# A two-layer hybrid decoder trunk: one attention step instead of two between the filler products

## The chip, the cores and the metric

The kernel runs on the 8 cores of one Trainium2 chip. Each core computes one batch element of the eight, with its own copy of every weight, and nothing is exchanged between the cores. The metric is the device time in microseconds of the slowest core. Three runs of the kernel before took 2191.11, 2236.44 and 2409.27 us; the median is 2236.44 us.

## The reference, cut to what matters

Each of two layers has a mixing and a channel part. The mixing part makes one projection of the normed input, runs two attentions on it, and joins them with gates. The first attention looks back over a window of 128 positions, the second over blocks of 256: each query takes the three best fully past blocks and its own block, causally.

```python
def hybrid_layer(x, c, positions, ...):
    h = adaln(rms_norm(x, g_mix), sh1, sc1)
    proj = h @ w_in
    q_a, k_a, v_a, q_b, k_b, v_b, gate_a, gate_b = jnp.split(proj, IN_OFFSETS, axis=-1)
    ...
    y_a = swa_attention(q_a, k_a, v_a, sinks) @ w_o_swa
    y_b = moba_attention(q_b, k_b, v_b) @ w_o_moba
    mixed = jax.nn.sigmoid(gate_a) * y_a + jax.nn.sigmoid(gate_b) * y_b
    x = x + gt1[:, None, :] * (mixed @ w_out)
    h = adaln(rms_norm(x, g_mlp), sh2, sc2)
    u = jnp.square(jax.nn.relu(h @ w_up))
    x = x + gt2[:, None, :] * (u @ w_down)
```

The model width is 1024, the sequence 2048, the head width 64; each attention has 8 query heads, and the channel part is 4096 wide.

## The kernel before, in words

**One plan, five engines.** `make_plan` writes a flat list of items. Each engine's block walks this list in order and issues what concerns it, so the order of the items is the order of every engine's queue. Semaphores carry the data dependences. Nothing reorders the work at run time between two items of one engine.

**Stages.** The sequence is cut in four slices s = 0 to 3 of 512 positions. A layer first projects and norms all queries and keys, then runs the attention for the four slices one after the other, then the rest of the mixing and the channel part. The change touches the attention part alone, which in the first layer goes from about 278 to 626 us of the span and in the second from about 1333 to 1675 us.

**Steps.** An attention step is one key chunk of 128 positions for two heads. On TensorE it has a score part (`att_qk`: matmuls of 64 rows for each of the two heads, lines 786, 796 and 800; line 796 adds the block bias in slices 2 and 3) and a value part (`att_pv`, line 822: eight matmuls of 65 columns, with the exponentiated scores as the weights). Between them ScalarE exponentiates both heads at once (line 969), and for some chunks VectorE multiplies by a mask (line 1126 in the window kind, line 1130 in the block kind).

**Groups.** `groups(s)` (line 344) makes the list of a slice: four groups of kind `sw` with the one or two chunks of a window, one for every 128 queries, and then for each of four pairs of heads p the block kind `mb` with 4s + 4 chunks, taken two at a time. The chunks of an `sw` group, and all chunks of one p, add up in one accumulator (banks 4 and 5 of PSUM).

**The loop around them.** For every group the loop at lines 416 to 441 emits, in this order: the score parts of this group; the masks of the group before; a share of the filler; `emit_tr`, four transposes of the last finished accumulator (line 832), if there is one; and the value parts of the group before (`emit_pv`). When a group ends an accumulator, VectorE divides it out (`att_ev`: lines 1139 and 1141 or line 1146, and then line 1152) and frees the banks; the transpose and the first value matmul of the next accumulator both wait for that. Score tiles alternate between bank pairs (0, 1) and (2, 3), so the score part of step n waits for the exponent of step n - 2. The exponentiated tiles have four buffers.

**The filler.** The filler is other matmul work of the same layer, cut in pieces that count 8, 4, 3 or 1 units; 8 units are eight matmuls of 512 columns. Slice 0 has the value projections (`v_fill`, 15 pieces of 8), slice 1 the gate and output projections of slice 0 (`mix_fill`, alternating pieces of 8 and 4) with the block selection of slices 2 and 3 in between (`gb_fill`), slices 2 and 3 the pieces of `out_fill` (8 of 8) and then of `mix_fill`. They are taken until the units done reach the share that the group index asks for:

```python
early = s > 0 and gi < 2
...
want = total * (gi + 1) / len(gs)
while alive and done < want and not (early and gi == 0):
```

The totals are 120, 196, 250 and 256 units. The first group of slices 1 to 3 takes none. What is left at the end of a slice is emitted there. The filler uses banks 6 and 7 and its results leave by VectorE or ScalarE.

Of the kernel before, what the change touches and what calls it, by code (L numbers as in the profile page):

```python
# [122 lines left out]
def make_plan():  # L123
# [87 lines left out]
    for l in range(L):  # L211
# [132 lines left out]
        def groups(s):  # L344
            out = []
            for tq in range(4):
                i = s * 4 + tq
                ch = [i - 1, i] if i > 0 else [i]
                out.append(dict(kind='sw', steps=[dict(c=c, tq=tq, first=c == ch[0], last=c == ch[-1], q0=0,
                                                       diag=c == i) for c in ch]))  # L350
            for p in range(4):
                nch = 4 * s + 4
                for g in range(nch // 2):
                    out.append(dict(kind='mb', steps=[dict(c=j, p=p, first=j == 0, last=j == nch - 1,
                                                           q0=max(j - 4 * s, 0) * 128, diag=j >= 4 * s,
                                                           bias=s >= 2 and j < 4 * s + 2)
                                                      for j in (2 * g, 2 * g + 1)]))
            return out

        def emit_qk(g, s):  # L360
# [49 lines left out]
        prev = turn = None  # L410
        for s in range(4):
            gs = groups(s)
            fill, total = fillers(s)
            done = 0
# [98 lines left out]
        for idx in range(16):  # L513
            g, s = idx // 4, idx % 4
# [908 lines left out]
```

## Time and profile before

| what | value |
|---|---|
| median of three runs | 2236.44 us |
| the profiled execution's own time | 2205.1 us |
| its span on the slowest core | 2203.4 us |
| TensorE busy | 1987.8 us, 90% |
| VectorE busy | 1052.3 us, 48% |
| ScalarE busy | 823.0 us, 37% |
| GpSimd busy | 632.8 us, 29% |
| granted TensorE clock, mean of that core | 0.978 |
| share of TensorE in the chain that ended last | 74% |

The span is that of the slowest of eight cores; the others lie between 2182.1 and 2195.9 us. A busy time counts the union of an engine's instructions. The end of a matmul in the profile is modelled, and two matmuls that follow each other overlap in it, so the distance between the starts of two matmuls tells what one costs the engine, and its duration doesn't. The profiled execution lies 1.4% below the median of the three runs.

### The profile page before, as it was taken

Reading aid. Unit: us, or ns where it says so; the run is one execution under the profiler, and the core shown is the slowest. Engines: PE = TensorE matmul, PEld = TensorE weight load, DVE = VectorE, ACT = ScalarE, POOL = GpSimd, SP = SyncE. Lnnn points to the kernel's source line nnn. Section 1 sums busy time; section 2 is a strip of 40 time slices with the busy share of each in tenths; the row PEclk is TensorE's granted clock in tenths of the full one; section 3 lists DMA queues with packets and bytes.
Section 4 is the critical chain, followed back from the end, with each engine's and each line's share of the span. In section 5 each row is a group of like instructions: output and inputs, shape, how many; then the busy total and the mean of one; then the engine's idle time right before and its main releaser. Section 6 shows DMA issues by size and latency. Waiting matters only on the chain.

```text
span 2203.4 us, 42371 instructions; the slowest of 8 cores (2182.1 to 2203.4 us)
## 1 busy us (share of the span) xinstructions
PE 1987.8 (90%) x13132; PEld 953.7 (43%) x13132; DVE 1052.3 (48%) x1916; ACT 823.0 (37%) x1249; POOL 632.8 (29%) x621
## 2 busy tenths in 40 slices
PE   0577799899999999899998898899999999999997
PEld 0233354444444444344443335444444444444443
DVE  1477666434255334334456886643424644444443
ACT  1344345465654111111234544556565511111110
POOL 1244300101023444344434441010102333333334
PEclk9898999999999999999999999999999999999999
DMA  9864280201016444644492017010101421212112
GB/s 176 199 73 78 20 135 1 49 1 40 2 53 126 68 77 67 63 68 75 89 115 87 11 29 123 14 49 2 40 2 50 114 44 34 43 35 42 36 67 87
DMA packets 40370, 136.94 MB, mean 62 GB/s; under 512 B 8292, under 2 KB 8420, under 8 KB 32996
## 3 DMA queue, kind: packets, MB, share of 16 engines
q0 software_dynamic: 21872, 85.11, 25.1%
q1 hardware_dynamic: 18292, 49.13, 7.6%
q8 instruction: 124, 2.03, 0.4%
q14 instruction: 82, 0.67, 0.1%
HBM read 202.00 MB, written 17.32 MB: 100 GB/s over the span
## 4 chain that ended last, share of the span: by engine, by line
PE 74%; DVE 9%; DMA 7%; issue 5%; ACT 2%; another core or an unknown queue 1%; DVEq 0%; POOL 0%; SPq 0%; ACTq 0%; POOLq 0%
PE PS L890 19%; PE PS L882 19%; PE PS L856 10%; PE PS L864 5%; PE PS L873 4%; PE PS L822 4%; PE PS L800 3%; PE PS L750 3%; PE PS L796 2%; PE PS L768 2%; DMA SB<-x 2%; DVE PS L1086 2%; DVE SB L1079 1%; DVE SB L1089 1%
## 5 line engine op out<-in xcount | busy, mean ns | idle before, releaser
L1278 POOL TENSOR_TENSOR SB<-SB 128x512 f32<-128x512 f32 x320 | 407.2, 1274 | 1107.3 <-DVE SB L1208 1014.6
L882 PE MATMUL PS<-SB 128*128 128x512 bf16 x2048 | 485.4, 381 | 5.5 <-DVE SB L1072 5.3
L890 PE MATMUL PS<-SB 128*128 128x512 bf16 x2048 | 482.0, 379 | 0.6 <-DVE SB L1214 0.3
L980 ACT ACTIVATE SB<-PS 128x512 f32<-128x512 f32 x256 | 152.5, 597 | 685.3 <-PE PS L882 683.5
L969 ACT ACTIVATE SB<-PS 128x1024 bf16<-128x1024 f32 (+3 forms) x382 | 329.4, 914 | 169.3 <-PE PS L800 106.5
L1214 DVE SCALAR_TENSOR_TENSOR SB<-PS,SB 128x512 bf16<-128x512 f32 x256 | 177.0, 691 | 410.2 <-ACT SB L980 408.5
L1208 DVE TENSOR_TENSOR SB<-PS,SB 128x512 f32<-128x512 f32 x320 | 220.8, 691 | 180.9 <-PE PS L890 110.9
L890 PEld LDWEIGHTS PS<-SB 128*128 128x128 bf16 x2048 | 200.0, 98 | 243.4 <-issue 3.7
L882 PEld LDWEIGHTS PS<-SB 128*128 128x128 bf16 x2048 | 197.1, 98 | 236.9 <-issue 9.8
L856 PE MATMUL PS<-SB 128*128 128x512 bf16 x1024 | 242.1, 379 | 8.6 <-DVE SB L1198 6.1
L750 PE MATMUL PS<-SB 128*128 128x512 bf16 x832 | 209.8, 398 | 25.1 <-DVE SB L1079 22.3
L1198 DVE SCALAR_TENSOR_TENSOR SB<-SB,PS 128x512 f32<-128x512 f32 x128 | 87.7, 685 | 274.5 <-PE PS L864 264.2
L1270 POOL TENSOR_TENSOR SB<-SB 128x512 f32<-128x512 bf16 x104 | 121.3, 1168 | 194.9 <-DVE SB L1079 181.3
L856 PEld LDWEIGHTS PS<-SB 128*128 128x128 bf16 x1024 | 96.4, 98 | 131.5 <-issue 22.2
L975 ACT ACTIVATE SB<-PS 128x512 f32<-128x512 f32 x128 | 76.3, 596 | 178.1 <-PE PS L856 162.0
L750 PEld LDWEIGHTS PS<-SB 128*128 128x128 bf16 x832 | 80.6, 101 | 133.1 <-issue 59.4
L864 PE MATMUL PS<-SB 128*128 128x512 bf16 x512 | 132.2, 381 | 0.2
L873 PE MATMUL PS<-SB 128*128 128x512 bf16 x512 | 123.8, 395 | 8.3 <-DVE SB L1208 5.3
L822 PEld LDWEIGHTS PS<-SB 128*128 128x128 bf16 x2672 | 105.1, 97 | 49.5 <-issue 19.6
L822 PE MATMUL PS<-SB 128*128 128x65 bf16 x2672 | 115.9, 193 | 10.4 <-DVE SB L1130 6.1
L946 ACT ACTIVATE SB<-PS 128x512 bf16<-128x512 f32 x104 | 62.0, 596 | 169.2 <-PE PS L750 159.1
L1079 DVE SCALAR_TENSOR_TENSOR SB<-PS,SB 128x512 bf16<-128x512 f32 x104 | 77.5, 746 | 81.8 <-ACT SB L952 81.5
(99 smaller groups left out, 1620.6 us busy)
## 6 DMA issues: line engine op xcount, KB each, us to landing
SB<-x SPq DMA_DIRECT2D x32, 512.0 KB, 15.3
SB<-w_up POOLq DMA_DIRECT2D x16, 1024.0 KB, 9.1
SB<-w_down POOLq DMA_DIRECT2D x16, 1024.0 KB, 9.5
SB<-w_ada POOLq DMA_DIRECT2D x48, 256.0 KB, 4.2
SB<-w_kvq POOLq DMA_DIRECT2D x8, 1024.0 KB, 38.2
SB<-w_ada POOLq DMA_DIRECT2D x16, 512.0 KB, 7.5
SB<-w_gate POOLq DMA_DIRECT2D x8, 1024.0 KB, 9.9
xsp<-SB SPq DMA_DIRECT2D x16, 512.0 KB, 4.8
```

The source lines that it names most:

```text
L750: ins = e.matmul(ps(it.t.b, 512), w[:, k, it.p * 128:it.p * 128 + 128], h[:, k], start=k == 0, stop=k == 7)
L822: ins = e.matmul(ps(4 + b, 260)[:, j * 65:(j + 1) * 65], p_[:, b, j * 128:(j + 1) * 128], V[:, c, hd], start=s_['first'] and j == 0, stop= ...
L856: ins = e.matmul(ps(it.t.b, 512), w[:, k, jc:jc + 128], h[:, k], start=k == 0, stop=k == 7)
L864: ins = e.matmul(ps(it.t.b, 512), w[:, k, it.j * 128:(it.j + 1) * 128], A[:, 4 * it.gi + k], start=k == 0, stop=k == 3)
L873: ins = e.matmul(ps(it.t.b, 512), m[:, k, it.tq * 128:(it.tq + 1) * 128], w[:, k], start=k == 0, stop=k == 7)
L882: ins = e.matmul(ps(it.t.b, 512), w[:, k, fc:fc + 128], h[:, k], start=k == 0, stop=k == 7)
L890: ins = e.matmul(ps(it.t.b, 512), u[:, f, it.tq * 128:(it.tq + 1) * 128], w[:, f], start=f == 0, stop=f == 7)
L969: e.activation(out=Pb(s_['n'])[:, :, q0:512], in_=ps(s_['t'].b, 2, 512)[:, :, q0:512], func=AF.Exp, scale=SCALE).then_inc(sem['pexp'], 1)
L980: e.activation(out=sqb(it.n), in_=ps(it.t.b, 512), func=AF.Square).then_inc(sem['sqd'], 1)
L1208: e.tensor_tensor(out=yt(it.n), in0=ps(it.t.b, 512), in1=G[:, it.hf * 512:(it.hf + 1) * 512], op=ALU.mult).then_inc(sem['ytmp'], 1)
L1214: e.scalar_tensor_tensor(out=ub(it.ub)[:, it.f], in0=ps(it.t.b, 512), scalar=0.0, in1=sqb(it.n), op0=ALU.is_gt, op1=ALU.mult).then_inc(sem ...
L1278: e.tensor_tensor(out=xh, in0=xh, in1=yt(it.n), op=ALU.add).then_inc(sem['xadd'], 1)
```

## The change

The block attention's chunks are no longer taken in pairs: every chunk is a group of its own. The four `sw` groups of a slice stay as they are. As the number of groups of a slice, `len(gs)`, is also the divisor of the filler's share, the filler is dealt out differently over all groups of the slice, the `sw` groups too.

```diff
             for p in range(4):
                 nch = 4 * s + 4
-                for g in range(nch // 2):
+                for g in range(nch):
                     out.append(dict(kind='mb', steps=[dict(c=j, p=p, first=j == 0, last=j == nch - 1,
                                                            q0=max(j - 4 * s, 0) * 128, diag=j >= 4 * s,
                                                            bias=s >= 2 and j < 4 * s + 2)
-                                                      for j in (2 * g, 2 * g + 1)]))
+                                                      for j in (g,)]))
             return out
```

## Rows read from the trace of the kernel before

**Rows 1.** The page's head and its first part.

```profile
span 2203.4 us, 42371 instructions; the slowest of 8 cores (2182.1 to 2203.4 us)
```

**Rows 2.** Groups by line: shapes, xcount | busy us, mean ns | idle before, releasers.

```profile
L969 ACT ACTIVATE SB<-PS 128x1024 bf16<-128x1024 f32 (+3 forms) x382 | 329.4, 914 | 169.3 <-PE PS L800 106.5 <-PE PS L786 59.8
...
L822 PE MATMUL PS<-SB 128*128 128x65 bf16 x2672 | 115.9, 193 | 10.4 <-DVE SB L1130 6.1 <-issue 1.6 <-DVE SB L1126 1.3
...
L800 PE MATMUL PS<-SB 64*128 64x512 bf16 (+3 forms) x640 | 103.9, 346 | 3.2 <-ACT SB L969 2.4
...
L786 PE MATMUL PS<-SB 64*128 64x512 bf16 x124 | 19.7, 381 | 4.3 <-ACT SB L969 2.3 <-DVE SB L1089 1.5
```

**Rows 3.** TensorE's waits, whole span: who for whom, us in total, times, longest.

```profile
PE PS L822 <- DVE SB L1130: 6.1, 5, 1.5
...
PE PS L832 <- DVE SB L1152: 4.7, 10, 0.7
PE PS L796 <- ACT SB L969: 4.2, 14, 0.4
...
PE PS L800 <- ACT SB L969: 2.4, 6, 0.5
```

**Rows 4.** Timeline of TensorE, end of slice 3, layer 0: start us, us, instruction, xcount.

```profile
611.06 0.65 PE L822 MATMUL PS<-SB 128*128 128x65 bf16 x16
611.64 0.39 PE L796 MATMUL PS<-SB 64*128 64x512 bf16 x2
...
612.09 0.38 PE L796 MATMUL PS<-SB 64*128 64x512 bf16 x2
612.30 0.38 PE L800 MATMUL PS<-SB 64*128 64x512 bf16 x2
612.62 1.04 PE L864 MATMUL PS<-SB 128*128 128x512 bf16 x4
613.49 0.66 PE L822 MATMUL PS<-SB 128*128 128x65 bf16 x16
```

**Rows 5.** Timeline of TensorE, start of slice 3: a value part ahead of filler.

```profile
501.01 0.59 PE L822 MATMUL PS<-SB 128*128 128x65 bf16 x14
501.44 1.03 PE L864 MATMUL PS<-SB 128*128 128x512 bf16 x4
```

**Rows 6.** Timeline of TensorE, late in slice 3: a group that waits for ScalarE.

```profile
605.94 0.67 PE L822 MATMUL PS<-SB 128*128 128x65 bf16 x16
607.00 0.39 PE L796 MATMUL PS<-SB 64*128 64x512 bf16 x2 [0.40 <-ACT SB L969]
...
607.92 0.39 PE L796 MATMUL PS<-SB 64*128 64x512 bf16 x2 [0.31 <-ACT SB L969]
```

**Rows 7.** Busy us in a stretch of window groups and in the blocks of slice 3.

```profile
284.00:297.00 13.00, 12.48 (x140) 7.76 (x138) 10.21 (x22) 6.41 (x7) 0.00 (x0) 1.00 1.01 159
520.00:619.00 99.00, 96.20 (x956) 48.22 (x952) 28.69 (x59) 66.55 (x80) 6.08 (x5) 1.00 0.01 2
```

The columns are the stretch, its length, the busy time of TensorE's matmuls, its weight loads, VectorE, ScalarE and GpSimd with their counts, TensorE's granted clock, the DMA share and GB/s.

**Rows 8.** Timeline of all engines, window groups of slice 0, layer 0.

```profile
286.70 1.28 DVE L1126 TENSOR_TENSOR SB<-SB 128x1024 bf16<-128x1024 bf16 x2
...
287.59 0.95 PE L822 MATMUL PS<-SB 128*128 128x65 bf16 x16
287.90 0.68 DVE L1114 CAST SB<-PS 128x512 bf16<-128x512 f32 x1
...
288.47 0.67 PE L786 MATMUL PS<-SB 64*128 64x512 bf16 x4
...
289.19 1.95 PE L773 MATMUL PS<-SB 128*128 128x128 bf16 x32
...
289.64 0.69 DVE L1152 TENSOR_TENSOR SB<-PS,SB 128x512 bf16<-128x512 f32 x1 [0.17 <-DVE SB L1141]
290.25 1.28 DVE L1126 TENSOR_TENSOR SB<-SB 128x1024 bf16<-128x1024 bf16 x2
290.97 0.39 PE L832 MATMUL PS<-SB 128*128 128x128 bf16 x4
```

## The prediction

> **What bounds the kernel now.** The page's head and first part come first: the span is 2203.4 us [rows 1], and TensorE is busy for 90% of it, so a gain must take idle time or dead time from TensorE, and whatever makes TensorE stand makes the kernel longer. The groups by line give the size of what is touched: line 800 has 640 matmuls, two for every block step, so there are 320 block steps in the two layers, and 382 exponents in all [rows 2]. The waits by pair then say what TensorE loses now. For the score tiles of the block steps it waits 4.2 + 2.4 = 6.6 us, 20 times, for ScalarE's exponent; for the masks of the block kind 6.1 us; for the divided accumulator, ahead of the transposes, 4.7 us [rows 3]. These are small. A stretch of 99 us inside the blocks of slice 3 shows TensorE at 96.20 us and ScalarE at 66.55 [rows 7]: ScalarE has room, so halving a group can win only the bunching of two exponents, not a bound. Last, the timeline shows what the sum of busy times hides, the distance between the starts of neighbouring matmuls. That view decides the case.
>
> **Change of kind of matmul.** The change makes 160 block groups into 320. No instruction is added, and no DMA moves past another of its queue in a way that matters, but TensorE goes round "scores, filler, values" 160 times more. Within filler the distance is 0.87 / 4 = 0.217 us, and from filler to the value part nothing is added (612.62 to 613.49) [rows 4]. Between scores and filler it is not so: two pairs of score matmuls start 0.45 us apart (611.64 to 612.09), thus 0.22 a pair, but from the last pair to the filler it is 0.32 (612.30 to 612.62): 0.10 us is added. Ahead of the scores it is the same: 14 value matmuls take 0.43 us when filler follows, 0.031 each [rows 5], so 16 should take 0.49, but they take 0.58 when scores follow [rows 4]: 0.09 to 0.10 added. Neither is in the list of waits, since a matmul's modelled end covers the gap. One round costs 0.195 us, and 160 more cost 160 x 0.195 = **+31.2 us**. A group without filler goes from scores straight to values, which also crosses both borders, so it is no cheaper. Nothing covers this: it is TensorE's own time in stretches where TensorE sets the pace.
>
> The Trainium skill (TensorEngine Tiling (Array Packing), Key Properties) says that a change of tiling mode, unlike a change of tile, drains TensorE; the score matmuls are of 64 rows and all others of 128, so this rule speaks against the change. The trace agrees in kind, with 0.10 us at each border. How large a drain would be at most is a rival below.
>
> **Waits that go.** With two steps in a group, the second score tile waits for the last exponent of the group before. In [rows 6] scores could start at 605.94 + 0.58 = 606.52 and start at 607.00, a loss of 0.48 where the idle column says 0.40. With one step the exponent of step n has the filler of two groups before step n + 2 needs its banks, and the value part of n, which stands ahead of that, needs it anyway: these waits go. They are 6.6 us, and each hides up to 0.38 - 0.21 = 0.17 more (duration less distance of a score matmul [rows 4]): 6.6 + 20 x 0.17 = 10.0, and I add 2 for delays too short to be listed: **-12 us**. The bounds are -6.6 and -15. What is late next is the exponent at the value part. From the end of scores n to values n lie two shares of filler, the values of n - 1 (0.29 to 0.39) and the scores of n + 1 (0.3 to 0.5, or 0.9 to 1.0 with the bias): without any filler in both, 0.7 to 1.4 us against some 1.2 (my estimate) for an exponent, 0.914 on average with the narrow ones in it [rows 2], and its hand-overs. By the loop's rule two empty groups in a row come three times per layer, in slice 3 where the bias lengthens the scores: about 0.
>
> **The filler moves out of the window groups.** This comes with the divisor. Counting pieces against the wanted share, the first four groups of slices 0 to 3 take 40, 47, 40 and 32 units before and 24, 23, 24 and 16 after; the groups number 12, 20, 28, 36 before and 20, 36, 52, 68 after. A window group occupies VectorE a long time: mask to mask is 290.25 - 286.70 = 3.55 us with one evacuation of 0.68 in it [rows 8], so 2.87 without filler plus 0.085 for each unit. TensorE needs without filler about 0.53 (scores) + 0.58 (values) + 0.25 (transposes) = 1.35, plus 0.217 for each unit. At the average share of a group before (10, 9.8, 8.9, 7.1) TensorE lacks 0.2, 0.2, 0.35 and 0.6 us against VectorE; after (6, 5.4, 4.8, 3.8) it lacks 0.7, 0.8, 0.9 and 1.0. The difference is 2.2 us per window group summed over the slices; three of the four groups feel it, as the first starts on an idle VectorE: 2.2 x 3 x 2 layers = **+13 us**. Bounds: 0, if VectorE's backlog is always covered, and +25, if every one of the some 7 empty window groups per layer stands for the whole 1.86 us from the end of the values to the end of the division (288.47 to 290.33 [rows 8]). The filler that left runs later, in blocks that TensorE already bounds, so it gives nothing back there. The head start is worth most in slice 0.
>
> **Turns without filler.** The transposes and the first values of the next accumulator wait for the division, lines 1146 and 1152, about 1.1 us after the values in the block kind and up to 1.86 in the window kind. Before, nearly every turn has 4 or 8 units (0.87 or 1.73 us) and 0.3 to 0.9 of scores in front of it, and TensorE waits 4.7 us in all [rows 3]. After, by the same counting, the fifth group past the start (index 5) of slices 1 to 3 is empty, and of the 12 turns between head pairs of a layer four are (one in slice 2, all three in slice 3). That is seven turns at some 0.5 us, twice: **+7 us**. Bounds 0 and +10.
>
> **Sum.** 2205.1 (the profiled execution's own time) + 31.2 - 12 + 13 + 7 = 2244 us. I shave 1 us for the start of slice 2, where the filler's results wait for the gate vector and one piece less stands behind them: **2243 us**, 1.7% above the profiled execution. That execution lies 1.4% under the median of 2236.44 shown, so against the median the forecast is +0.3%; the change itself I put at +38 us. Two per cent, 44 us, is about what a measurement of this kernel can tell from no change.
>
> **Rivals.**
>
> Not slower: the borders cost nothing extra. If the weight load at a border is pulled ahead as soon as a group has fewer steps, or if the 0.10 us is a property of two pairs in a row and not of the change of rows, the 31 us are not paid, and with short stalls the sum is 2205 - 12 + 0 to 7, about 2197. It decides below 12 / 160 = 0.075 us per round. For it speaks that the profile lists neither border as a wait; against it, that the 0.10 us stands at both borders [rows 4] and is missing where filler meets filler or values. Chance 0.08.
>
> The border costs are paid, but the stalls of VectorE are not, because ScalarE's and VectorE's bunching falls too: 2205 + 31 - 15 = 2221. Chance 0.14.
>
> VectorE takes over the window groups: the empty groups stand at the transposes and then again at the masks, which VectorE does only after the division. Then the +13 becomes +25 and the +7 becomes +10: 2205 + 31 - 12 + 35 = 2259. For it speaks 10.21 us of VectorE in 13 [rows 7]; against it, that window groups are only 16 of 176 a layer. Chance 0.16.
>
> Late exponents: some 45 groups a layer are empty in the blocks; if each makes the value part wait 0.25 us, for the exponent or the mask, that is 90 x 0.25 = 22 us more, 2265. Against it, ScalarE at two thirds [rows 7]. Chance 0.08.
>
> A whole drain at each new border: the rest of a matmul after its streaming is 0.38 - 0.21 = 0.17 us [rows 4], two borders 0.34, 160 rounds 54 us: 2266. The rows say 0.10. Chance 0.04. The Trainium skill's rule on draining (same page and section) would read this way if the drain were never overlapped.
>
> **Chances and range.** The forecast (2230 to 2255) has 0.50. Faster by over 2% (under 2161) needs more than all waits of [rows 3]: 0.01. The forecast's upper third and the three slow rivals lie above 2249: 0.36. The rest, 0.63, is within 2%. The range leaves out the not-slower rival and little more: 2216 to 2268.
>
> **What would show each step.** On the changed kernel's timeline: 352 score parts, each with 0.10 us to what follows and values with 0.10 us to the scores. Waits of lines 796 and 800 for line 969 near nothing. Waits of line 832 for line 1152 and of line 822 for lines 1126 and 1130 up from 4.7, 1.3 and 6.1, in the window groups and at empty turns. Waits of line 822 for line 969 new but small. If score-to-filler distances fall to 0.22, the largest term is wrong; if line 832 waits under 5 us, the stall terms are; and if the stretch outside the attention changes, the cause lies elsewhere.

## The result and the profile after

The changed kernel is slower: the ratio to the kernel before is 1.0395, with a 95% interval of 1.0314 to 1.0476. The forecast was 2243 us, with a range up to 2268; the profiled execution took 2283.08 us of its own, 78 us more than the 2205.1 before. (The plain median of its four runs, 2310.23 us, holds executions in which the cores of a die ran at a lower clock; the ratio leaves these out.) So the sign was right and the size was not: 78 us against 38. By the ratio the loss is 3.95% with an interval of 0.8% on either side, 87 us of the about 2195 us that the kernel before takes; its profiled execution was some 10 us longer than that.

The head of the page after, with TensorE's share and one group by line:

```profile
span 2281.4 us, 42288 instructions; the slowest of 8 cores (2264.0 to 2281.4 us)
...
PE 2020.6 (89%) x12889; PEld 963.1 (42%) x13132; DVE 1061.3 (47%) x1916; ACT 831.1 (36%) x1249; POOL 633.0 (28%) x621
...
L822 PE MATMUL PS<-SB 128*128 128x65 bf16 x2672 | 144.8, 195 | 30.1 <-DVE SB L1130 18.9
```

The last line answers to the one of line 822 in [rows 2]: the same 2672 value matmuls, with 30.1 us of idle time in front of them where 10.4 stood. The stretches of attention and of the channel part of layer 0, by windows (length, busy TensorE, its weight loads, VectorE, ScalarE, GpSimd, granted clock, DMA share, GB/s); first the kernel before, on core 1, its slowest; the third row is the channel part of layer 0:

```profile
278.40:617.50 339.10, 316.44 (x2946) 160.93 (x2946) 149.72 (x337) 193.28 (x238) 22.87 (x21) 0.98 0.19 36
1332.90:1666.40 333.50, 314.42 (x2946) 160.73 (x2946) 149.68 (x337) 193.11 (x238) 22.89 (x21) 0.99 0.17 37
696.00:1159.40 463.40, 446.69 (x2457) 209.49 (x2456) 193.77 (x338) 102.38 (x181) 191.90 (x197) 0.98 0.52 79
```

and the changed kernel, on core 0, its slowest:

```profile
274.60:654.40 379.80, 336.32 (x2912) 166.31 (x2964) 153.91 (x338) 198.07 (x239) 22.85 (x21) 0.96 0.15 32
1364.60:1743.20 378.60, 335.15 (x2904) 165.45 (x2956) 154.28 (x338) 198.31 (x240) 22.85 (x21) 0.96 0.15 33
733.60:1189.40 455.80, 442.78 (x2409) 209.43 (x2456) 193.76 (x338) 102.36 (x180) 192.18 (x197) 0.99 0.51 80
```

The first row grew by 40.7 us and the second by 45.1, together more than the 78 us between the two profiled executions; the channel part went from 463.4 to 455.8 us. The cause lies in the two attention stretches. TensorE's waits after, in the form of [rows 3]:

```profile
PE PS L832 <- DVE SB L1152: 32.5, 27, 5.0
...
PE PS L822 <- DVE SB L1130: 18.9, 18, 1.5
...
PE PS L822 <- DVE SB L1126: 3.4, 9, 1.2
PE PS L786 <- ACT SB L969: 3.1, 5, 1.0
...
PE PS L822 <- ACT SB L969: 2.3, 8, 0.4
```

The 4.2 and 2.4 us of lines 796 and 800 for the exponent are gone, as forecast. But line 832, the transposes, waits 32.5 us for the divided accumulator instead of 4.7, and line 822 waits 18.9 us for the masks instead of 6.1. Four waits of 1.5 us each for a mask, at the starts of slices 2 and 3 where window scores are followed at once by values, are in both sums; they are not new.

**An account from the distances.** As the list of waits leaves out what a matmul's modelled end covers, I took every distance between the starts of neighbouring matmuls in the two stretches of core 1 (from the first to the last score matmul of a layer), took off the streaming time (columns / 2.4 GHz) and, where rows change from 64 to 128 or back, up to 97 ns as the border; what is left above 25 ns is called a wait. These are sums of my own over some 5,900 distances:

| us, both layers | before | after | difference | forecast |
|---|---|---|---|---|
| borders | 36.8 (382) | 67.7 (702) | +30.9 | +31.2 |
| waits at block scores, behind scores or values | 12.7 | 3.9 | -8.8 | -12 |
| block scores to values, no filler between | 0 | 12.1 (14) | +12.1 | 0 |
| window scores to values, at the slice starts | 6.6 (6) | 6.1 (4) | -0.5 | |
| ahead of the transposes (from scores or filler) | 6.9 | 36.9 | +30.0 | +20, these two and the next row |
| transposes to the first values behind them | 6.5 | 17.4 | +10.9 | |
| values to values, to or inside the window scores | 8.4 | 12.2 | +3.8 | |
| inside the filler | 19.2 | 16.2 | -3.0 | |
| both stretches | 672.6 | 753.3 | +80.7 | +39 |

What is missing to the last row is distances under 25 ns, small classes, and 36 matmuls, most of them values, that the new order brings ahead of a layer's last score matmul.

A part of these waits is TensorE's clock. In the two stretches of core 1 the record shows 1.2 GHz for 17 us in 5 places before and for 48 us in 11 places after. The distances that are twice their streaming time there hold 7.1 us more than at 2.4 GHz before and 16.1 after, 9 us of the loss; 6.5 and 11.4 us of this lie inside the filler. So in the row of the filler the clock went up by 4.9 us and the true waits down from 12.7 to 4.8.

**The borders** look in the changed kernel as they did in [rows 4]. TensorE's timeline at the end of a head pair in slice 3:

```profile
597.98 0.29 PE L822 MATMUL PS<-SB 128*128 128x65 bf16 x4
598.20 0.39 PE L796 MATMUL PS<-SB 64*128 64x512 bf16 x2
598.42 0.38 PE L800 MATMUL PS<-SB 64*128 64x512 bf16 x2
598.74 1.90 PE L856 MATMUL PS<-SB 128*128 128x512 bf16 x7
```

Four value matmuls of 0.03 us each take 0.22 until the scores start, 0.10 more than their own time; the last score pair takes 0.32 where a pair takes 0.22. This now happens at every step and not at every second.

**A late mask behind two groups without filler**, all engines, slice 3, shortly before:

```profile
594.61 0.33 PE L800 MATMUL PS<-SB 64*128 64x384 bf16 x2
594.87 0.42 PE L822 MATMUL PS<-SB 128*128 128x65 bf16 x8
595.09 1.30 ACT L969 ACTIVATE SB<-PS 128x768 bf16<-128x768 f32 x2
595.22 0.28 PE L800 MATMUL PS<-SB 64*128 64x256 bf16 x2
596.00 0.29 DVE L1130 TENSOR_TENSOR SB<-SB 128x256 bf16<-128x256 bf16 x1 [2.00 <-ACT SB L969]
596.44 0.34 PE L822 MATMUL PS<-SB 128*128 128x65 bf16 x6 [0.94 <-DVE SB L1130]
```

The scores of a diagonal step start at 594.61, its exponent at 595.09, its mask runs from 596.00 to 596.29, and its values can start at 596.44. That is 1.83 us; TensorE has only the values of one step and a narrow score part to put in between, and stands from about 595.4. Two shares of filler belong between these scores and their values, and both are empty. It is so in all 14 waits of this class on core 1: seven a layer, four in slice 0 at 0.87 us and three in slice 3, of 0.5, 1.0 and 1.0 us. Twelve end with a mask, the two of 0.5 us with an exponent. In the kernel before, values follow block scores at once in 6 places and wait in none; now they do in 82.

**A turn without filler**, a little later:

```profile
600.47 0.23 PE L822 MATMUL PS<-SB 128*128 128x65 bf16 x2
...
600.80 0.21 DVE L1146 RECIPROCAL SB<-PS 128x8 f32<-128x8 f32 x1 [0.80 <-PE PS L822]
600.86 0.38 PE L800 MATMUL PS<-SB 64*128 64x512 bf16 x2
601.18 0.69 DVE L1152 TENSOR_TENSOR SB<-PS,SB 128x512 bf16<-128x512 f32 x1 [0.17 <-DVE SB L1146]
...
602.13 0.38 PE L832 MATMUL PS<-SB 128*128 128x128 bf16 x4 [0.89 <-DVE SB L1152]
```

The last values of a head pair start at 600.47, the division ends at 601.87, the transposes start at 602.13. Only one score part stands in between, and it is over by about 601.1: a wait of 0.96 us by start distance, beyond streaming and border. Fourteen of these between block scores and transposes make 16.6 us, 1.2 us each; between window scores and transposes the waits went from 2.9 to 15.1 us.

### The profile page after: what moved, and what is told of

It reads as the page before. It is cut to its first block, busy times and chain, and to the rows that moved or that the text cites. A ratio compares the mean times of both kernels' runs of the same rounds, so it can differ in the third digit from the quotient of the medians.

```text
span 2281.4 us, 42288 instructions; the slowest of 8 cores (2264.0 to 2281.4 us)
## 1 busy us (share of the span) xinstructions
PE 2020.6 (89%) x12889; PEld 963.1 (42%) x13132; DVE 1061.3 (47%) x1916; ACT 831.1 (36%) x1249; POOL 633.0 (28%) x621
## 4 chain that ended last, share of the span: by engine, by line
PE 76%; DVE 8%; issue 6%; DMA 4%; ACT 3%; another core or an unknown queue 1%; DVEq 0%; SPq 0%; POOL 0%; ACTq 0%; POOLq 0%
PE PS L890 19%; PE PS L882 19%; PE PS L856 10%; PE PS L864 5%; PE PS L873 5%; PE PS L822 4%; PE PS L750 3%; PE PS L800 3%; PE PS L796 2%; PE PS L768 2%; DVE PS L1086 2%; DVE SB L1079 1%; PE PS L741 1%; DMA SB<-x 1%
## 5 line engine op out<-in xcount | busy, mean ns | idle before, releaser
L969 ACT ACTIVATE SB<-PS 128x1024 bf16<-128x1024 f32 (+3 forms) x382 | 339.9, 915 | 260.3 <-PE PS L800 209.4
L1214 DVE SCALAR_TENSOR_TENSOR SB<-PS,SB 128x512 bf16<-128x512 f32 x256 | 176.9, 691 | 411.4 <-ACT SB L980 411.4
L890 PEld LDWEIGHTS PS<-SB 128*128 128x128 bf16 x2048 | 200.3, 98 | 243.8 <-issue 4.6
L882 PEld LDWEIGHTS PS<-SB 128*128 128x128 bf16 x2048 | 196.8, 98 | 230.4 <-issue 2.5
L822 PE MATMUL PS<-SB 128*128 128x65 bf16 x2672 | 144.8, 195 | 30.1 <-DVE SB L1130 18.9
L822 PEld LDWEIGHTS PS<-SB 128*128 128x128 bf16 x2672 | 120.9, 98 | 115.9 <-issue 69.1
L856 PEld LDWEIGHTS PS<-SB 128*128 128x128 bf16 x1024 | 93.5, 99 | 133.7 <-issue 36.9
L750 PEld LDWEIGHTS PS<-SB 128*128 128x128 bf16 x832 | 80.8, 101 | 135.6 <-issue 62.7
L800 PE MATMUL PS<-SB 64*128 64x512 bf16 (+3 forms) x640 | 114.4, 353 | 0.8 <-issue 0.2
```

Of the source, the lines that this page charges most:

```text
L750: ins = e.matmul(ps(it.t.b, 512), w[:, k, it.p * 128:it.p * 128 + 128], h[:, k], start=k == 0, stop=k == 7)
L800: ins = e.matmul(ps(b + hf, 512)[:, q0:512], kT[r, p, ks], A[r, 4 + p, q0:512], start=not s_['bias'], stop=True)
L822: ins = e.matmul(ps(4 + b, 260)[:, j * 65:(j + 1) * 65], p_[:, b, j * 128:(j + 1) * 128], V[:, c, hd], start=s_['first'] and j == 0, stop= ...
L856: ins = e.matmul(ps(it.t.b, 512), w[:, k, jc:jc + 128], h[:, k], start=k == 0, stop=k == 7)
L882: ins = e.matmul(ps(it.t.b, 512), w[:, k, fc:fc + 128], h[:, k], start=k == 0, stop=k == 7)
L890: ins = e.matmul(ps(it.t.b, 512), u[:, f, it.tq * 128:(it.tq + 1) * 128], w[:, f], start=f == 0, stop=f == 7)
```

## The experiments

All ratios are to the kernel before, run on the same chip, with 95% intervals. "Attention" is the sum of the two stretches on core 1, defined as above (672.6 us before, 753.3 after); waits given by place are sums of start distances on core 1 too. Line numbers in the rows are those of each kernel; lines of a few more or less than before are the same statements.

**The border by itself** (e5_rows64 and its control e6_rows128). One small matmul, its result unused, ahead of every block group's values:

```diff
                 elif it.k == 'att_pv':
+                    if it.kind == 'mb':
+                        e.matmul(ps(4, 512)[:, 288:352], identb[0:64, 0:128], identb[0:64, 0:64], start=False,
+                                 stop=True, skip_group_check=True)
```

The control has `identb[0:128, ...]` for both operands.

> The kernel before, with one matmul of 64 rows and 64 columns (result unused) put between the filler and the value part of each of the 160 block groups: two more borders per group, nothing else. Theory: 160 x (0.195 + 0.027) = +35 us, less where the value part waits anyway: +28 to +36, ratio 1.013 to 1.016. Rival (a border costs nothing, the 0.10 us belongs to pairs of score matmuls): as e6_rows128, about +4 us.

> As e5_rows64, but the added matmul has 128 rows: no border. Every theory: 160 x 0.027 = +4 us, up to +8 if its weight load shows, ratio 1.002 to 1.004. The difference from e5_rows64 is the price of 320 borders.

Measured: 1.0142 (1.0099 to 1.0185), attention 698.5 us, against 1.0014 (0.9976 to 1.0051) and 671.9 us. The difference is 1.28% of 2200, 28 us, or 0.176 us for each of 160 pairs of borders, 0.088 us a border. The intervals together leave some 12 us on either side of the 28; the attention stretches differ by 26.6 us, and the distances below give the price of one border without that noise. TensorE's timeline in the 64-row kernel and, behind it, in the control:

```profile
542.83 1.89 PE L859 MATMUL PS<-SB 128*128 128x512 bf16 x8
544.66 0.20 PE L805 MATMUL PS<-SB 64*128 64x64 bf16 x1
544.79 0.67 PE L825 MATMUL PS<-SB 128*128 128x65 bf16 x16
```

```profile
541.06 1.89 PE L859 MATMUL PS<-SB 128*128 128x512 bf16 x8
542.78 0.19 PE L805 MATMUL PS<-SB 128*128 128x64 bf16 x1
542.81 0.65 PE L825 MATMUL PS<-SB 128*128 128x65 bf16 x16
```

Eight filler matmuls and the step to the 64-row one take 1.83 us, to the 128-row one 1.72; from the small matmul to the values it is 0.13 and 0.03 us. So 0.10 us stands at each border, on the way in and on the way out, and none without a change of rows. The rival that the distance belonged to pairs of score matmuls falls. Whether the engine empties itself at a change of rows or loads weights there that it can't load ahead, no run tells apart.

**The visit to the values alone** (e4_values). Scores in pairs as before; the values of a pair's two steps apart, each behind half of the group's filler.

```diff
-                want = total * (gi + 1) / len(gs)
-                ...
+                for h in range(max(len(parts), 1)):
+                    want = total * (gi + (h + 1) / max(len(parts), 1)) / len(gs)
+                    ...
+                        if parts:
+                            turn = emit_pv(parts[h], prev[1])
```

> The kernel before, with scores of the block groups in pairs as before, but the values of the two steps apart, each behind half of the group's filler: 320 visits to the values, 160 to the scores. Theory: values and filler are both of 128 rows, so a visit more costs no border: -4 to +5 us, ratio 0.998 to 1.002. Rival B (it is the number of rounds and their hand-overs that costs, whatever the shapes): half of 31 us, +15 us or more, ratio 1.007.

Measured: 1.0095 (1.0069 to 1.0121), attention 690.1 us. The time is what the rival forecast and mine is missed, but the reason is not the rival's: the borders are the same 382 and 36.8 us. What is new is scores to transposes, 17.1 us in 16 waits, at turns whose first half took no filler, as the waits show:

```profile
PE PS L837 <- DVE SB L1157: 19.7, 23, 1.7
```

These are the transposes waiting for the division: 19.7 us where [rows 3] has 4.7. Here a stall at an empty turn was met without any new border, at 1.07 us each. I had put such a turn at 0.5.

**The dealing of the filler alone** (e2_deal): pairs of steps, with the changed kernel's weights.

```diff
-                want = total * (gi + 1) / len(gs)
+                done_groups = gi + 1 if gi < 4 else 4 + 2 * (gi - 3)
+                want = total * done_groups / (4 + 2 * (len(gs) - 4))
```

> Two-step block groups as before, but the filler is dealt with the changed kernel's weights: a window group counts 1 and a two-step block group 2, so the window groups lose about half of their filler. Theory: no new border and no empty block group; only the stalls of the window groups come, +12 to +25 us, ratio 1.006 to 1.012, and the waits of line 832 for line 1152 rise from 4.7 to 12 or more. Rival A: most of the changed kernel's loss, +45 to +75 us, ratio 1.02 to 1.034. Rival B (dealing is harmless, it is the number of rounds): 0.

Measured: 1.0023 (1.0009 to 1.0036), attention 673.2 us. The waits ahead of the transposes did rise (longest 5.3 us):

```profile
PE PS L833 <- DVE SB L1153: 19.1, 12, 5.3
```

but the total hardly moved. By the distances, window scores to transposes went from 2.9 to 16.1 us, while waits inside the filler fell by 7.7 and waits at block scores by 7.4: the filler that left the window groups was useful in the blocks, and one long wait only changed its place (below). So the dealing costs 5 us with pairs, and all of Rival A's 45 falls.

**Single steps with the dealing of before** (e1_share):

```diff
-                want = total * (gi + 1) / len(gs)
+                done_groups = gi + 1 if gi < 4 else 4 + (gi - 3) / 2
+                want = total * done_groups / (4 + (len(gs) - 4) / 2)
```

> Single-step block groups as in the changed kernel, but the filler is dealt by the share of the kernel before: a window group counts 1 and a one-step block group 1/2, so the window groups get back what they had. Theory (four terms: borders +31 us, late masks and exponents at empty block groups +12, stalls at empty turns and in window groups +44, saved score waits -8): the window groups' part of the stalls goes, some 25 us, the rest stays: +50 to +58 us over the kernel before, ratio 1.023 to 1.027; score-to-filler distances stay 0.31 us. Rival A (borders cost nothing, all of the loss is the dealing): +15 to +25 us, ratio about 1.010.

Measured: 1.0307 (1.0283 to 1.0332), attention 740.9 us, 12.4 us less than the changed kernel. Window scores to transposes are back at 2.5 us. But 12 block turns are still empty, 18.0 us, and block scores to values still hold 13.3. The dealing is worth 12 us in the changed kernel and not 25.

**Filler at the places that wait** (e3_cover): e1_share, and a group with a transpose or a masked step in front of it takes 4 units or more.

```diff
+                held = turn is not None or (s > 0 and prev is not None and any(st['m'] for st in prev[0]['steps']))
+                took = 0
-                while alive and done < want and not (early and gi == 0):
+                while alive and (done < want or (held and took < 4)) and not (early and gi == 0):
                     ...
+                        took += v
```

> As e1_share, but a group with a finished accumulator to transpose, or (slices 1 to 3) with a masked step to multiply with values, takes at least 4 units of filler, ahead of its share. Theory: the stalls at empty turns and the late masks go too; what stays is the borders less the saved score waits: +22 to +32 us over the kernel before, ratio 1.010 to 1.015. Rival A: as fast as the kernel before or faster by the 8 us of score waits, ratio 0.996 to 1.000.

Measured: 1.0273 (1.0241 to 1.0305), attention 734.3 us: 6.6 us less than e1_share, not the 25 expected. The waits say why:

```profile
PE PS L826 <- DVE SB L1134: 13.3, 16, 1.5
PE PS L826 <- ACT SB L973: 12.3, 28, 0.7
...
PE PS L836 <- DVE SB L1156: 5.1, 11, 0.8
```

The transposes wait 5.1 us, nearly as before. But the values now wait 12.3 us for the exponent, 28 times, where they waited 2.3 us in the changed kernel. The filler is fixed: a piece that covers one turn leaves another group empty, and two empty groups in a row put values behind an unmasked exponent too.

**Smaller pieces** (e8_fine, e9_fine_share and the control e10_fine_pairs): every 8-unit piece is cut in two halves of four matmuls, the first half as an item that only TensorE executes.

```diff
+                    add('pre', kind='gate', **kw)
+                    yield 4
-                    add('gate', ...)
-                    yield 8
+                    add('gate', f=1, **kw)
+                    yield 4
```

The same is done to the value and output projections.

> The changed kernel, with every 8-unit piece of filler cut in two of 4 (half of its eight matmuls each, same work): three of 176 groups a layer are then empty instead of some 50 past the first ones. Theory (borders, stalls where a group is empty, late masks and exponents where a group is empty, less saved score waits): only borders and saved waits are left, and a rest of the window groups' stalls, 31 - 8 + 0 to 10 = +23 to +33 us over the kernel before, ratio 1.010 to 1.015; the waits of line 832 for line 1152 fall from 32.5 us to under 10. Rival C (VectorE is too busy in the window groups, empty or not): +50 us or more, ratio 1.023.

> As e8_fine, with the share of the kernel before between window and block groups (e1_share). Seven empty groups, each with a transpose or a value part behind it. Theory: +22 to +30 us, ratio 1.010 to 1.014, the same as e8_fine within 5 us, since e2_deal showed that dealing alone costs 5 us. Rival C: 15 us or more below e8_fine.

> The kernel before (two-step groups, its own dealing) with the filler in pieces of 4 units. No border is added. Theory: three groups without filler get some, the score waits of 10 us shrink by a third or so: 0 to -5 us, ratio 0.998 to 1.000. If a split piece costs by itself (its second half comes later, its bank is held longer), +2 us or more, and e8_fine holds that cost too.

Measured: 1.0459 (1.0420 to 1.0498), 1.0428 (1.0398 to 1.0459) and, for the control, 1.0169 (1.0145 to 1.0193). All three expectations failed, and the control says that the experiment is not clean: halves cost 37 us with pairs of steps. The control's waits name it:

```profile
PE PS L894 <- DVE SB L1230: 17.6, 10, 4.1
...
PE PS L884 <- ACT SB L997: 12.6, 12, 1.5
```

The filler and the transposes share two PSUM banks. A piece cut in two holds its bank through a group boundary, its result comes later, and the next piece waits for the evacuation; that this is what the 37 us are is my reading of these rows, and no run tests it alone. Against the control, single steps cost 64 and 57 us here, about as much as in e1_share (67), though next to no group is empty. Of these, 31 are borders. In e9_fine_share 24.1 us stand at filler to transposes and 14.7 at filler to values, where the control has 12.7 and 0.2. So an empty group is not a condition. It fits this that a share of 4 units, 0.87 us, is not enough cover for a chain that lasts 1.8 us, and that single steps shorten the time between a step's scores and its values; but the banks held by halves stand in the same waits, so it is not shown here.

**Mask or exponent** (e15_after_nomask): the changed kernel without the masks of the block kind.

```diff
-                st['m'] = nxt('mask') + 1 if (g['kind'] == 'sw' or st['diag']) else None
+                st['m'] = nxt('mask') + 1 if g['kind'] == 'sw' else None
```

> The changed kernel without the masks of the block kind (the part left out; the values then wait for the exponent itself). The changed kernel waits 15.1 us between scores and values of empty groups, 14 of these waits at the masks of line 1130, about 1.1 us each; a mask is 0.29 us and the hand-over to it and from it about 0.25. Theory: half of these waits goes, the rest is the exponents' own latency, and the division comes a little earlier: -8 to -14 us against the changed kernel, ratio to the kernel before 1.033 to 1.036. Rival (the masks wait behind other work of VectorE, the exponents are early): all 15 us and more go, -18 us or more, ratio 1.031 or less.

Measured: 1.0328 (1.0307 to 1.0349), attention 739.3 us, 14.0 less than the changed kernel. Block scores to values fell from 12.1 (12 masks, 2 exponents) to 3.5 us (6 exponents), 8.6 us less. The 6.1 us of the slice starts went too, from window scores to values, and those stand in the kernel before as well, while the scores behind them wait 5.8 us more; the 15.1 with 14 masks of the expectation seems to count two of them in. So the 14.0 us are not all the change's: of what the change added, the masks of the block kind hold about 8.6 us. With the mask and its two hand-overs taken away the exponents are mostly early enough.

**The gate vector** (e12_gate and e14_after_gate). One load of the vector that scales the attention's output is issued ahead of the attention instead of in slice 2.

```diff
-            if s == 0:
-                add('g_load', l=l, w=0, free=('ytmp', count.get('y', 0)))
...
+        add('g_load', l=l, w=0, free=('ytmp', count.get('y', 0)))
         prev = turn = None
```

In the kernel before VectorE stands 7.71 us for it, and TensorE's filler behind VectorE; in the changed kernel the same wait stands ahead of the transposes. First before, then after:

```profile
407.50 1.29 DVE L1208 TENSOR_TENSOR SB<-PS,SB 128x512 f32<-128x512 f32 x2 [7.71 <-DMA SB<-gates]
408.33 3.15 PE L873 MATMUL PS<-SB 128*128 128x512 bf16 x7 [4.59 <-DVE SB L1208]
```

```profile
420.48 1.29 DVE L1208 TENSOR_TENSOR SB<-PS,SB 128x512 f32<-128x512 f32 x2 [7.34 <-DMA SB<-gates]
...
423.26 0.58 PE L832 MATMUL PS<-SB 128*128 128x128 bf16 x4 [4.95 <-DVE SB L1152]
```

> The kernel before with one edit: the load of the mixing part's gate vector is issued ahead of the attention's first group, and not in slice 2 behind four loads of x. The buffer is free by then. Theory: TensorE's wait of 4.6 us in layer 0 (line 873 for line 1208, held by the gate vector) and of 0.9 us in layer 1 goes and nothing takes its place: -4 to -6 us, ratio 0.997 to 0.998. Rival: VectorE's backlog in the window groups of slice 2 shows instead: 0 to -2 us.

> The changed kernel with the early load of the gate vector. In it the wait for that vector stands at the transposes (5.1 us at scores to transposes in layer 0), not at the filler. Theory: -5 to -8 us against the changed kernel, ratio to the kernel before 1.035 to 1.037.

Measured: 0.9974 (0.9963 to 0.9985), attention 663.8 us, for the kernel before with the early load: about 6 us faster. For the changed kernel with it 1.0360 (1.0341 to 1.0380), attention 747.6 us, 5.7 us less. Window scores to transposes fell from 15.1 to 11.5 us and the first values behind the transposes by 1.7. So some 4 of the 30 us ahead of the transposes are not new but moved there from the filler, and the same wait shows as the 5.3 us of e2_deal.

**Filler at the slice starts** (e7_early, e11_early2, e13_gate_early2). These go for the waits between window scores and values in the kernel before. The expectations speak of six of 1.6 us; by the distances four are of 1.5 us, in slices 2 and 3, and the two of slice 1 are of 0.2 and 0.3 us.

```diff
 # e7_early
                 if early and gi == 0:
+                    done += next(fill)
                     turn = emit_pv(*prev)
 # e11_early2, and e13_gate_early2 with the early gate vector
                 early = s > 0 and gi < 2
+                if early and s > 1:
+                    done += next(fill)
                 if early and turn is not None:
```

> The kernel before with one edit: the first group of slices 1 to 3 takes one filler piece (8 units) ahead of the value part that ends the slice before, where TensorE waits 1.6 us for a mask (scores to values, six times). Theory: those six waits of 1.6 us go, and part of the 0.7 to 0.9 us at the transposes behind them: -6 to -12 us, ratio 0.994 to 0.997. Rival: the piece only moves VectorE's queue, the division of the accumulator is late by the same amount: 0, ratio 0.999 to 1.001.

> The kernel before, but in slices 2 and 3 the first two groups take one piece of 8 units each ahead of the transposes and values that end the slice before (e7_early put one ahead of the values alone, in slices 1 to 3, and the transposes waited instead). Theory: four waits of 1.6 us at the values and four of 0.7 us at the transposes go, less what VectorE's queue gives back: -4 to -9 us, ratio 0.996 to 0.998. Rival: the transposes wait for VectorE, behind the pieces' evacuations that wait for the gate vector, by as much as is won: 0 to +5.

> e11_early2 and e12_gate together. In e11_early2 four value waits of 1.6 us and most of the transposes' waits at the slice starts were gone, but 15 us stood at transposes behind filler, as VectorE was held by the gate vector. Theory: with the vector there in time, -10 to -15 us, ratio 0.993 to 0.996. Rival (VectorE's own load in the window groups gives it back): no faster than e12_gate.

Measured: 1.0054 (1.0033 to 1.0075), 1.0045 (1.0023 to 1.0068) and 0.9959 (0.9944 to 0.9974). The first two missed what I expected: the waits at the values were gone, but the transposes waited for a VectorE that was held by the gate vector. In e7_early, in e11_early2 and in e13_gate_early2, in this order:

```profile
PE PS L833 <- DVE SB L1153: 23.8, 11, 9.5
```

```profile
PE PS L834 <- DVE SB L1154: 17.0, 7, 8.2
```

```profile
PE PS L833 <- DVE SB L1153: 2.1, 6, 0.6
```

With the vector there in time the third is the fastest kernel of the study, 0.4% or 9 us under the kernel before. Its expected 10 us at least is missed by little, and its gain over e12_gate (attention 660.0 against 663.8 us) lies within the two intervals. The four waits of 1.5 us had not gone in any of the three: they stand one step earlier, between the window scores and the filler piece put in, at 1.44 us each, as that piece waits for VectorE too (line 1203, the last sum of the mixing part, which its matmuls read).

## Why the prediction was wrong, step by step

**Change of kind of matmul, +31.2 us: right.** The account gives +30.9 for 320 more borders, and e5_rows64 less e6_rows128 gives 28, with some 12 on either side, for as many. This was read from start distances in [rows 4, 5], which neither the list of waits nor the busy times hold. By the Trainium skill (TensorEngine Tiling (Array Packing), Key Properties) a change of tiling mode drains TensorE. The traces agree in kind: 0.10 us at each border and 0.00 where the rows stay 128. The rival with a whole drain, 54 us, falls.

**Waits that go, -12 us: right mechanism, 8.8 measured.** The 6.6 us of [rows 3] went. The 2 us that I added for short delays, and a part of the hidden 0.17 us each, were not there to be won.

**"Late next", about 0: a step that failed.** The trace has 12.1 us between block scores and values, 11 of it at the masks; without the masks 3.5 are left (e15_after_nomask). I compared TensorE's cover with the exponent alone, at 1.2 us. The chain is scores, exponent, hand-over, mask, hand-over, and lasts 1.83 us where the step is on the diagonal. The condition that I named, two empty groups in a row, held at all 14 waits, but they are seven a layer and not three: I left out slice 0, where every step is on the diagonal. My fourth rival named this with 22 us and a chance of 0.08; it was the nearest to the truth in kind, and its count of 90 groups at 0.25 us should have been 14 at 0.9.

**Filler out of the window groups, +13: about right in size, in part by luck. Turns without filler, +7: the term that was mis-sized, and a row was missing behind it.** Together they stand at about 45 us (30.0 + 10.9 + 3.8), some 4 of it the gate vector's wait moved. Window scores to transposes grew by 12.2 us and undoing the dealing (e1_share) gives back 12, so the first term fits. It was worked out as if VectorE were occupied for the whole time from mask to mask, though [rows 7] has it busy for 10.21 us of 13, and the same dealing with pairs costs 5 us in all (e2_deal). (By the numbers given, the difference per window group is 2.1 and not 2.2 us.) The turns were counted right: seven a layer, and there are 14 such waits. Their price was wrong: I put one at 0.5 us, and it costs 1.2 us at the transposes (16.6 us in 14), as the division takes longer than the one score part left in front of it. e4_values shows the price without a border: 17.1 us for 16. And the term put no price of its own on the first values behind the transposes, though it names them; they took 10.9 us more. For less than half of the 17.4 us after does the trace name a releaser, 4.4 us for window masks and 2.4 for exponents; the rest, mostly 0.2 to 0.5 us each, has none, and its cause stays open.

**The clock, not in the sum at all.** TensorE spent 48 us instead of 17 at 1.2 GHz in the two stretches, which costs 9 us; it lies inside other rows of the account.

**The sum.** Every stall but the late masks was bounded on its own, the upper bounds together gave 2205 + 31 - 7 + 35 = 2264, and the result of 2283 lies above. What went wrong is the stalls: turns at 0.5 us that cost 1.2 (+10), late masks at 0 that cost 12, first values behind transposes, not priced apart, that cost 11, and 9 for the clock, in part inside these. I think that the stalls have one cause. Halving the group halves the time between a step's scores and its values, and between an accumulator's end and its transposes; the shortest of these intervals then lies under the chain through ScalarE and VectorE. Neither e3_cover nor the smaller pieces dealt it away. That this interval is the one cause of all the rows is my reading of the experiments, not a run by itself: e4_values and e15_after_nomask show two of its places, and no run lengthens the interval alone.

**The rivals.** "The borders cost nothing" is refuted. "VectorE takes over the window groups" (2259) and "late exponents" (2265) both came true in part and at once; I had let them exclude each other.

**What would have shown it.** The mark that I gave for it, line 832's wait, went to 32.5 us, and line 822's for line 1130 from 6.1 to 18.9. The stretch outside the attention did not grow, and the score-to-filler distances stayed at 0.32, as the prediction has them.

## What to carry to other kernels

When the unit between two interleaved streams is halved, don't ask only what each hand-over costs: write down the longest chain through the other engines that has to fit between two visits (here scores, exponent, mask, values: 1.8 us), and compare it with the smallest interval of the new order, empty shares included. Fixed filler covers a fixed time; count the places that need it before and after. And read start distances, not the idle column: a change between matmuls of 64 and of 128 rows costs 0.10 us each way, and no list of waits shows it.

## What the runs showed of the hardware

The two directions of the border cost the same, 0.09 to 0.10 us, and a matmul of 128 rows in the same place costs its 0.03 us alone (e5_rows64, e6_rows128).

TensorE's clock fell more often. The granted clock is 0.96 of 2.4 GHz in the two attention stretches after and 0.98 and 0.99 before. On core 1 there are five stretches at 1.2 GHz inside the attention before, one of them right behind the 4.6 us wait for the gate vector, and eleven after, one of them right behind a 2.8 us wait at the transposes. Matmuls of 512 columns that start there stand 0.427 us apart, and 0.216 elsewhere. In all this costs 7 us before and 16 after. The fastest kernel, e13_gate_early2, has no stretch at 1.2 GHz in its attention.

Cutting the filler's pieces in halves that hold a PSUM bank through one more group cost 37 us with pairs of steps (e10_fine_pairs), with no work added; the bank is the likely cause and not a tested one.
